# Mixture of experts: VectorE turns the next expert's gathered rows between the second and the third group

## The chip, the cores and the metric

The kernel runs on one core of one Trainium2 chip. The metric is the time of one execution on the device in microseconds (us), lower is better. The core's engines run side by side, each with its own program in order: TensorE (PE) multiplies matrices, VectorE (DVE), ScalarE (ACT) and GpSimd (POOL) work on rows, SyncE (SP) issues most of the transfers, and 16 DMA engines move them. They meet at semaphores, on which an engine waits for a count.

## What is computed

One layer of a decoder: sparse attention and pooling over 536 rows, then 32 experts of which each row uses 4. Only the experts matter here:

```python
def expert_block(args):
    xe, e = args
    gu = xe @ w_gu[e] + b_gu[e]
    gate = jnp.minimum(gu[:, :D_EXPERT], SWIGLU_LIMIT)
    up = jnp.clip(gu[:, D_EXPERT:], -SWIGLU_LIMIT, SWIGLU_LIMIT)
    act = (up + 1.0) * gate * jax.nn.sigmoid(SWIGLU_ALPHA * gate)
    return act @ w_down[e] + b_down[e]
```

The result of each row is added, times its gate, to the row's sum. All of it is float32; D_EXPERT is 1024, so an expert's weights are 8 MB (gate and up) and 4 MB (down).

## The kernel before

The expert stage takes one expert after another, with room for 96 rows each, in three groups of 32 rows. For every expert these things happen:

- **Weights.** SP loads six pieces of 2 MB per expert. Gate-and-up piece 0 has two buffers, one in the ring and `ring_more`, in turn; pieces 1 to 3 and the two down pieces have one buffer each. So piece 0 of the next expert is loaded ahead (`gu_load`, L434), piece 1 waits until TensorE is done with the old piece 1 in its third group (`gu_free`), pieces 2 and 3 likewise, and the down pieces (`down_load`, L438) wait for `down_done`, which TensorE gives in the middle and at the end of its last step of the expert. SP issues all of them from one queue in program order.
- **TensorE.** Group 0, 1 and 2 of gate-and-up (`gu_step`, L1278), each over the eight depth steps, each ending with `round_done`; between group 0 and 1 the small `pick` (L1235) gives the row numbers of the next expert. Then `down_wide` (L1284) multiplies the rows of group 0 and 1 with the down weights, and waits for `actT_ready` of group 1. Then `down_rest` (L1290) does the rows of group 2, and waits for `actT_ready` of group 2. Group 0 of the next expert waits for `hTe_ready`, its turned rows, and at depth step 6 for gate-and-up piece 3.
- **VectorE.** `compare` (L1648), a shuffle of the bias (L1706), then `group(ne, 0)`, `slot_rows` (row numbers of the next expert, L1663, and its gates), `group(ne, 1)`, `group(ne, 2)`. A `group` adds the bias (L1685), clamps (L1687, L1688), waits for ScalarE's sigmoid, multiplies (L1691, L1694) and transposes into `actT` (L1697), which releases TensorE. Then `keep` copies the row numbers for the scatter (L1669), and `turn_rows` transposes the next expert's gathered rows into `hTe` in twelve instructions (L1676), after a wait for the gather, `gath`.
- **GpSimd.** When the row numbers are there it issues the gather of the next expert's 96 rows (L636) from memory into `xg`. It issues the scatter (L653) that adds an expert's result to memory after ScalarE has scaled it (L840, L844). `xg`, `hTe`, `gu_t` and the row numbers have two buffers each.

`gather`, `keep`, `turn_rows` and the waits for `scat` and `gath` are in `pair`, the loop over two experts, on VectorE's side; this order is written out by hand.

Of the kernel before, what the change touches and what calls it, by code (L numbers as in the profile page):

```python
# [48 lines left out]
NE, TOPE = 32, 4  # L49
# [26 lines left out]
def build_step(nc, xT, xnat, consts, g_mix, w_mt, w_v, w_mix, pool_scale, w_bra, w_brp, w_out,  # L76
# [4 lines left out]
    with ctx:  # L81
# [3 lines left out]
        def sem(name):  # L85
            return ctx.enter_context(nc.semaphore(name))
# [191 lines left out]
        def bank(n, w=512, at=0):  # L278
            return PSF[:, 512 * n + at:512 * n + at + w]
# [25 lines left out]
        S = {n: sem(n) for n in names}  # L305
# [3 lines left out]
        gath = [sem(f"gathered{n}") for n in range(2)]  # L309
# [1060 lines left out]
        def _(dve):  # L1370
# [269 lines left out]
            def last_rows():  # L1640

                L(dve.scalar_tensor_tensor(out=idx_t[0:CAP], in0=iota_e[0:CAP, 0:NTILE], scalar=-float(P),
                                           in1=idx_f[0:CAP].broadcast_to([CAP, NTILE]), op0=ALU.mult, op1=ALU.add))
                dve.tensor_tensor(back[0:CAP], iota_row[0:CAP].unsqueeze(1).broadcast_to([CAP, NTILE, P]),
                                  idx_t[0:CAP].unsqueeze(2).broadcast_to([CAP, NTILE, P]), ALU.is_equal).then_inc(S["back_ready"], 1)

            def compare(e, u):
                dve.tensor_tensor(cmpm[u], iota_b.unsqueeze(1).broadcast_to([P, NTILE, CAP]),  # L1648
                                  posv[:, :, bass.ds(e, 1)].broadcast_to([P, NTILE, CAP]), ALU.is_equal).then_inc(S["cmp_ready"], 1)

            def slot_rows(nsel, u, taken=None, floats=False):

                dve.wait_ge(S["slot_ready"], nsel)
                sl = bank(6, 6, 400 + 8 * u)
                dve.scalar_tensor_tensor(out=unused[u][0:CAP], in0=trash[0:CAP], scalar=sl[0:CAP, 2:3], in1=trash[0:CAP], op0=ALU.mult, op1=ALU.subtract)\
                    .then_inc(S["unused_done"], 1)
                dve.wait_ge(S["unused_done"], 2 * nsel - 1)
                dve.scalar_tensor_tensor(out=unused[u][0:CAP], in0=sl[0:CAP, 1:2], scalar=-float(P), in1=unused[u][0:CAP], op0=ALU.mult, op1=ALU.add)\
                    .then_inc(S["unused_done"], 1)
                dve.wait_ge(S["unused_done"], 2 * nsel)  # L1660
                if floats:
                    L(dve.tensor_tensor(idx_f[0:CAP], sl[0:CAP, 0:1], unused[u][0:CAP], ALU.subtract))
                dve.tensor_tensor(idx_i[u][0:CAP, :], sl[0:CAP, 0:1], unused[u][0:CAP], ALU.subtract).then_inc(S["idx_ready"], 1)  # L1663
                if taken is not None:
                    dve.wait_ge(S["y_ready"], taken)
                    spread_gates(sl[:, 3:6], u)

            def keep(u):
                dve.tensor_copy(idx_y[u][0:CAP, :], idx_i[u][0:CAP, :]).then_inc(S["idx_kept"], 1)  # L1669

            def turn_rows(u):

                rows = xg[u].rearrange("p (k x) -> p k x", k=KD)
                for g in range(CAP // GRP):
                    for q in range(4):
                        ins = dve.transpose(hTe[u][32 * q:32 * q + 32, :, GRP * g:GRP * g + GRP],  # L1676
                                            rows[GRP * g:GRP * g + GRP, :, 32 * q:32 * q + 32])
                ins.then_inc(S["hTe_ready"], 1)

            def group(ne, g):  # L1680

                gu, sg, a = gu_t[g % 2], sg_t[g % 2], act_t[g % 2]
                n = ne * ROUNDS + g + 1
                dve.wait_ge(S["round_done"], n)
                dve.tensor_tensor(gu, bank(g), b_wide, ALU.add).then_inc(S["biased"], 1)  # L1685
                dve.wait_ge(S["biased"], n)
                dve.tensor_scalar(gu[:, 0:QW], gu[:, 0:QW], 7.0, None, ALU.min).then_inc(S["clamp_done"], 1)  # L1687
                dve.tensor_scalar(gu[:, QW:SEG], gu[:, QW:SEG], 7.0, -7.0, ALU.min, ALU.max).then_inc(S["up_full"], 1)  # L1688
                dve.wait_ge(S["clamp_done"], n)
                dve.wait_ge(S["sig_done"], n)  # L1690
                dve.tensor_tensor(gu[:, 0:QW], gu[:, 0:QW], sg, ALU.mult).then_inc(S["gated"], 1)  # L1691
                dve.wait_ge(S["up_full"], n)
                dve.wait_ge(S["gated"], n)
                dve.scalar_tensor_tensor(out=a, in0=gu[:, QW:SEG], scalar=1.0, in1=gu[:, 0:QW], op0=ALU.add, op1=ALU.mult)\  # L1694
                    .then_inc(S["act_full"], 1)
                dve.wait_ge(S["act_full"], n)
                dve.transpose(actT[:, :, GRP * g:GRP * g + GRP], a.rearrange("p (k x) -> p k x", k=KD)).then_inc(S["actT_ready"], 1)  # L1697

            def pair(b, i, first=False, last=False):
                for u in range(2):  # L1700
                    e = i * 2 + u
                    ne = b * NE + e
                    compare(e + 1, 1 - u)
                    dve.wait_ge(S["b_rows_in"], (ne + 1) * 16)
                    dve.sem_inc(S["may"], 1)
                    dve.stream_shuffle(b_wide, b_rows, [0] * GRP).then_inc(S["b_wide_done"], 1)  # L1706
                    dve.wait_ge(S["b_wide_done"], ne + 1)
                    group(ne, 0)
                    slot_rows(b * SELS + e + 2, 1 - u, taken=ne + 1, floats=last and u == 0)
                    group(ne, 1)  # L1710
                    group(ne, 2)

                    dve.wait_ge(S["idx_ready"], b * SELS + e + 2)
                    if u == 0:
                        dve.wait_ge(scat[1], (b * (NE // 2) + i + (1 if first else 0)) * 16)
                    else:
                        dve.wait_ge(scat[0], (b * (NE // 2) + i + 2) * 16)
                    keep(1 - u)
                    if u == 0:
                        dve.wait_ge(gath[1], (b * (NE // 2) + i + 1) * 16)  # L1720
                    else:
                        dve.wait_ge(gath[0], (b * (NE // 2 + 1) + i + 2) * 16)
                    dve.sem_inc(S["may"], 1)
                    if not (last and u == 1):
                        turn_rows(1 - u)
                    if last and u == 0:
                        last_rows()
                    if last and u == 1:
                        dve.sem_inc(S["hTe_ready"], 1)
                        dve.wait_ge(S["gates_set"], ne + 1)  # L1730
                        dve.wait_ge(S["wide_done"], ne + 1)
                        dve.tensor_scalar(y_last[0:64, 512:D], bank(3)[64:P], gate_a[u][64:P], None, ALU.mult)
                        dve.wait_ge(S["down_done"], ne * 2 + 2)
                        for j in range(2, 4):
                            ins = dve.tensor_scalar(y_last[64:CAP, QW * j:QW * j + QW], bank(4, QW)[GRP * j:GRP * j + GRP],
                                                    gate_b[u][GRP * j:GRP * j + GRP], None, ALU.mult)
                        ins.then_inc(S["y_rest"], 1)

            def experts(b, first=False):
                compare(0, 0)  # L1740
                if first:
                    gates()
                else:
                    slot_rows(b * SELS + 1, 0, taken=b * NE + 1)
                dve.wait_ge(S["idx_ready"], b * SELS + 1)
                keep(0)
                with dve.Fori(0, NE // 2 - 1 if first else NE // 2) as i:
                    pair(b, i, first)

            def last_pair():  # L1750
                pair(0, NE // 2 - 1, True, True)
# [129 lines left out]
```

## Time and profile before

| | |
|---|---|
| median of 3 runs | 1596.66 us (1596.02 to 1598.54) |
| the profiled execution, its time | 1597.36 us |
| span in its trace, first to last instruction | 1595.5 us |
| TensorE busy | 1538.9 us, 96% of the span |
| VectorE busy | 771.4 us, 48% |
| ScalarE busy | 278.6 us, 17% |
| mean granted TensorE clock | 0.99 |
| the stage of the experts | from about 534 to 1572 us of the span |
| moved in that stage | about 400 to 410 GB/s in each slice |

A view of busy time says which engine has little room; a view of waits says who in fact waited for whom. In the timeline one row is one or several like instructions of one engine with start and length, and in brackets at its end the idle time of the engine just before and what ended it.

### The profile page before, as it was taken

The numbers are of one execution on the slowest core, as the hardware profiler recorded it, in microseconds if no ns is written. First come the engines' busy times: TensorE is split into PE (matmuls) and PEld (weight loads), VectorE is DVE, ScalarE is ACT, GpSimd is POOL, SyncE is SP. The second block draws the span as 40 slices with busy tenths as digits, with TensorE's granted clock in tenths as the row PEclk, the third lists the DMA queues.
The fourth block names the chain that finished last, engine by engine and source line by source line (L and its number), as shares of the span: only waits on it lengthen the run. The fifth ranks groups of instructions, "written<-read, shape, count | busy, mean of one in ns | idle before, by whom it ended". The sixth has DMA issues, their size and how long they took to land.

```text
span 1595.5 us, 32865 instructions
## 1 busy us (share of the span) xinstructions
PE 1538.9 (96%) x13183; PEld 710.6 (45%) x13183; DVE 771.4 (48%) x2023; ACT 278.6 (17%) x553; POOL 202.9 (13%) x269
## 2 busy tenths in 40 slices
PE   9999999999999899999999999999999999999996
PEld 7677487787745333333333333333333333333332
DVE  4359638605523553445444453445344544445344
ACT  2310020006211111111211121111111121112113
POOL 3634310015100000000000000000000000000000
PEclk9999999999999799999999999999999999999998
DMA  7455755723262599999999999999999999999992
GB/s 242 156 173 182 257 168 186 251 60 120 93 289 76 199 410 410 401 400 410 411 404 401 402 409 406 403 395 410 408 398 400 406 407 403 405 401 412 406 389 109
DMA packets 70669, 505.26 MB, mean 317 GB/s; under 512 B 12530, under 2 KB 12978, under 8 KB 45387
## 3 DMA queue, kind: packets, MB, share of 16 engines
q1 hardware_dynamic: 60338, 484.79, 76.3%
q0 software_dynamic: 10272, 19.72, 5.0%
q8 instruction: 34, 0.56, 0.1%
q14 instruction: 25, 0.20, 0.0%
HBM read 491.08 MB, written 21.98 MB: 322 GB/s over the span
## 4 chain that ended last, share of the span: by engine, by line
PE 63%; DMA 32%; DVE 1%; issue 1%; ACT 1%; POOL 1%; SPq 0%; DVEq 0%; POOLq 0%; ACTq 0%
PE PS L1278 32%; DMA weight_ring<-w_gu 31%; PE PS L893 16%; PE PS L1202 3%; PE PS L944 2%; PE PS L1009 2%; PE PS L995 1%; PE PS L1059 1%; PE PS L958 1%; POOL weight_ring L601 1%; PE PS L1235 1%; PE PS L1104 0%; PE PS L1284 0%; DMA region_x<-xT 0%; PE PS L1126 0%
## 5 line engine op out<-in xcount | busy, mean ns | idle before, releaser
L1278 PE MATMUL PS<-weight_ring,region_experts 128*32 128x512 f32 x5376 | 599.6, 594 | 26.2 <-DMA weight_ring<-w_gu 25.9
L1278 PEld LDWEIGHTS PS<-weight_ring,region_experts 128*32 128x32 f32 x5376 | 170.2, 110 | 422.6 <-issue 365.9
L1685 DVE TENSOR_TENSOR region_experts<-PS,region_w 128x512 f32<-128x512 f32 x96 | 66.4, 692 | 485.3 <-PE PS L1278 485.3
L1284 PE MATMUL PS<-weight_ring,act_turned 128*32 128x512 f32 x2048 | 225.6, 592 | 0.0
L893 PE MATMUL PS<-region_x,region_w 128*128 128x260 f32 (+1 forms) x928 | 209.4, 385 | 1.0 <-DVE region_x L1495 1.0
L893 PEld LDWEIGHTS PS<-region_x,region_w 128*128 128x128 f32 x928 | 175.4, 190 | 32.9 <-issue 4.6
L1676 DVE STREAM_TRANSPOSE region_experts<-region_x 32x256 f32<-32x256 f32 x372 | 161.4, 434 | 4.7
L824 ACT ACTIVATE region_experts<-region_experts 128x256 f32<-128x256 f32 x96 | 40.0, 417 | 636.6 <-DVE region_experts L1687 636.6
L1284 PEld LDWEIGHTS PS<-weight_ring,act_turned 128*32 128x32 f32 x2048 | 66.7, 110 | 153.0 <-issue 153.0
L653 POOL DMA_INDIRECT y_acc<-region_x,idx_y x31 | 44.9, 1448 | 680.0 <-ACT region_x L844 658.0
L1290 PE MATMUL PS<-weight_ring,act_turned 128*32 128x256 f32 x2048 | 116.4, 379 | 0.0
L1290 PEld LDWEIGHTS PS<-weight_ring,act_turned 128*32 128x32 f32 x2048 | 66.7, 110 | 57.5 <-issue 19.1
L1278 PE MATMUL PS<-ring_more,region_experts 128*32 128x512 f32 x768 | 91.6, 594 | 0.0
L636 POOL DMA_INDIRECT region_x<-h_rows,idx_i x33 | 32.8, 992 | 334.3 <-DVE idx_i L1663 259.4
L1423 DVE MAX8 smalls<-weight_ring 8x8 f32<-8x1025 f32 (+4 forms) x96 | 71.6, 746 | 3.2
L840 ACT ACTIVATE region_x<-PS,smalls 64x512 f32<-64x512 f32 x62 | 42.3, 683 | 169.9 <-PE PS L1284 169.5
L1424 DVE MATCH_REPLACE8 weight_ring<-smalls,weight_ring 8x1025 f32<-8x1025 f32 (+4 forms) x96 | 69.9, 728 | 0.0
L844 ACT ACTIVATE region_x<-PS,smalls 32x256 f32<-32x256 f32 x124 | 57.6, 464 | 63.3 <-PE PS L1290 62.1
L1691 DVE TENSOR_TENSOR region_experts<-region_experts 128x256 f32<-128x256 f32 x96 | 40.9, 426 | 33.9 <-ACT region_experts L824 33.9
L1202 PE MATMUL PS<-weight_ring,region_h 128*128 128x512 f32 x128 | 55.6, 594 | 1.5 <-DVE region_h L1534 1.5
L893 PE MATMUL PS<-weight_ring,region_w 128*128 128x260 f32 x224 | 51.1, 385 | 0.0
L893 PEld LDWEIGHTS PS<-weight_ring,region_w 128*128 128x128 f32 x224 | 42.1, 190 | 9.6 <-issue 3.4
(269 smaller groups left out, 1093.9 us busy)
## 6 DMA issues: line engine op xcount, KB each, us to landing
weight_ring<-w_gu SPq DMA_DIRECT2D x112, 2048.0 KB, 13.2
weight_ring<-w_down SPq DMA_DIRECT2D x64, 2048.0 KB, 14.8
ring_more<-w_gu SPq DMA_DIRECT2D x16, 2048.0 KB, 23.0
region_w<-w_mt SPq DMA_DIRECT2D x33, 512.0 KB, 4.3
weight_ring<-cache_kT SPq DMA_DIRECT2D x64, 256.0 KB, 4.2
weight_ring<-cache_v SPq DMA_DIRECT2D x64, 256.0 KB, 4.0
weight_ring<-w_out SPq DMA_DIRECT2D x2, 2048.0 KB, 10.1
weight_ring<-bias_strip SPq DMA_DIRECT2D x1, 2560.0 KB, 12.1
```

Source lines behind the costliest of these rows:

```text
L653: po.indirect_dma_start(y_acc, bass.IndirectOffsetOnAxis(ap=idx_y[u][0:CAP, :], axis=0), ysc[u][0:CAP], None, bounds_check=NQ - 1, oob_is_ ...
L840: act.activation(ysc[u][0:64, 512 * h:512 * h + 512], bank(3)[64 * h:64 * h + 64], ACT.Copy, scale=gate_a[u][64 * h:64 * h + 64])
L844: ins = act.activation(ysc[u][64:CAP, QW * j:QW * j + QW], bank(4, QW)[GRP * j:GRP * j + GRP], ACT.Copy, scale=gate_b[u][GRP * j:GRP * j + ...
L893: mm = pe.matmul(PB[j % 2][:, a, 0:width], lhs(k), rhs(k)[:, width * a:width * a + width], start=(k == 0), stop=(k == nk - 1))
L1202: mm = pe.matmul(PB[(J_WO + n) % 2][:, a, :], sga[:, k, rows_of(t)], wo[a][:, k, :], start=(k == 0), stop=(k == KD - 1))
L1278: mm = pe.matmul(bank(g)[GRP * q:GRP * q + GRP], hTe[u][:, k, GRP * g:GRP * g + GRP], weights(k // 2, u)[:, k % 2, SEG * q:SEG * q + SEG], ...
L1284: mm = pe.matmul(bank(3)[GRP * j:GRP * j + GRP], actT[:, kk, GRP * g:GRP * g + GRP], w_dn[:, kk, 512 * h:512 * h + 512], start=(kk == 0), ...
L1290: mm = pe.matmul(bank(4, QW)[GRP * j:GRP * j + GRP], actT[:, kk, 64:CAP], w_dn[:, kk, QW * j:QW * j + QW], start=(kk == 0), stop=(kk == KD ...
L1423: L(dve.max(out=max8[0:rows], in_=sc))
L1424: L(dve.match_replace(out=sc, in_to_replace=max8[0:rows], in_values=sc, imm_value=TAKEN))
L1676: ins = dve.transpose(hTe[u][32 * q:32 * q + 32, :, GRP * g:GRP * g + GRP], rows[GRP * g:GRP * g + GRP, :, 32 * q:32 * q + 32])
L1685: dve.tensor_tensor(gu, bank(g), b_wide, ALU.add).then_inc(S["biased"], 1)
```

## The change

In VectorE's program of `pair`, the wait for the gather of the next expert's rows (`gath`), the count on `may` and `turn_rows` move from behind `group(ne, 2)` and `keep` to between `group(ne, 1)` and `group(ne, 2)`. The wait for the scatter (`scat`), `keep` and what follows stay behind group 2. No instruction is added or removed, and no other engine's program changes.

```diff
                     group(ne, 1)
-                    group(ne, 2)
-
-                    dve.wait_ge(S["idx_ready"], b * SELS + e + 2)
-                    if u == 0:
-                        dve.wait_ge(scat[1], (b * (NE // 2) + i + (1 if first else 0)) * 16)
-                    else:
-                        dve.wait_ge(scat[0], (b * (NE // 2) + i + 2) * 16)
-                    keep(1 - u)
                     if u == 0:
                         dve.wait_ge(gath[1], (b * (NE // 2) + i + 1) * 16)
                     else:
@@ -1723,6 +1715,14 @@
                     dve.sem_inc(S["may"], 1)
                     if not (last and u == 1):
                         turn_rows(1 - u)
+                    group(ne, 2)
+
+                    dve.wait_ge(S["idx_ready"], b * SELS + e + 2)
+                    if u == 0:
+                        dve.wait_ge(scat[1], (b * (NE // 2) + i + (1 if first else 0)) * 16)
+                    else:
+                        dve.wait_ge(scat[0], (b * (NE // 2) + i + 2) * 16)
+                    keep(1 - u)
                     if last and u == 0:
                         last_rows()
```

## Rows read from the trace of the kernel before

**Rows 1.** The page: the granted clock and the rate in 40 slices.
```profile
PEclk9999999999999799999999999999999999999998
...
GB/s 242 156 173 182 257 168 186 251 60 120 93 289 76 199 410 410 401 400 410 411 404 401 402 409 406 403 395 410 408 398 400 406 407 403 405 401 412 406 389 109
```
**Rows 2.** The chain that ended last, in order of time: start us, us, what.
```profile
831.82 1.92 PE PS L1278 x16
...
1043.44 15.82 DMA weight_ring<-w_gu
...
1545.96 1.92 PE PS L1278 x16
```
**Rows 3.** Waits of PE from 560 to 1560 us: total us, times, longest.
```profile
PE PS L1278 <- DMA weight_ring<-w_gu: 25.9, 31, 1.5
```
**Rows 4.** The timeline of one expert: start us, us, engine, line, op.
```profile
1033.48 0.98 POOL L636 DMA_INDIRECT region_x<-h_rows,idx_i  x1 [8.11 <-DVE idx_i L1663]
...
1039.00 0.45 DVE L1697 STREAM_TRANSPOSE act_turned<-region_experts 128x256 f32<-128x256 f32 x1
...
1043.31 0.69 DVE L1685 TENSOR_TENSOR region_experts<-PS,region_w 128x512 f32<-128x512 f32 x1 [3.86 <-PE PS L1278]
...
1045.87 0.45 DVE L1697 STREAM_TRANSPOSE act_turned<-region_experts 128x256 f32<-128x256 f32 x1
...
1046.27 5.36 DVE L1676 STREAM_TRANSPOSE region_experts<-region_x 32x256 f32<-32x256 f32 x12
...
1049.50 0.13 PEld L1290 LDWEIGHTS PS<-weight_ring,act_turned 128*32 128x32 f32 x4 [0.30 <-issue]
...
1052.04 2.06 SPq L438 DMA_DIRECT2D weight_ring<-w_down  x2
...
1053.17 0.35 PEld L1278 LDWEIGHTS PS<-weight_ring,region_experts 128*32 128x32 f32 x8
...
1059.31 1.92 PE L1278 MATMUL PS<-weight_ring,region_experts 128*32 128x512 f32 x16 [0.59 <-DMA weight_ring<-w_gu]
```
**Rows 5.** Line L636, all 33 gathers: issue to landing.
```profile
DMA to landing us min/median/max: 4.3/10.0/10.9
```
**Rows 6.** Line L636, the gather issued at 547.5 us.
```profile
L636 POOL DMA_INDIRECT region_x<-h_rows,idx_i x1: 985/985/985, 547.5 to 547.5; - x1
...
DMA to landing us min/median/max: 4.3/4.3/4.3
```
**Rows 7.** Line L636, the gather issued at 1552.4 us, the last.
```profile
L636 POOL DMA_INDIRECT region_x<-h_rows,idx_i x1: 977/977/977, 1552.4 to 1552.4; - x1
...
DMA to landing us min/median/max: 5.7/5.7/5.7
```
**Rows 8.** Line L434, gate-and-up piece 0 ahead of the gather of rows 4.
```profile
L434 SPq DMA_DIRECT2D weight_ring<-w_gu x1: 333/333/333, 1022.1 to 1022.1; - x1
...
DMA to landing us min/median/max: 22.5/22.5/22.5
```
**Rows 9.** Line L434, gate-and-up piece 1 issued at 553.8 us.
```profile
L434 SPq DMA_DIRECT2D weight_ring<-w_gu x1: 332/332/332, 553.8 to 553.8; - x1
...
DMA to landing us min/median/max: 9.2/9.2/9.2
```
**Rows 10.** Line L434, gate-and-up piece 1 issued at 1040.0 us.
```profile
DMA to landing us min/median/max: 9.4/9.4/9.4
```
**Rows 11.** Timeline at the end: the first matmul of the final stage.
```profile
1574.87 5.37 PE L1365 MATMUL PS<-region_x 128*128 128x512 f32 x8 [2.47 <-issue]
```
**Rows 12.** Stretches: us; PE, PEld, DVE, ACT, POOL busy; clock, DMA share, GB/s.
```profile
552.00:553.00 1.00, 1.00 (x16) 0.27 (x9) 0.86 (x3) 0.00 (x0) 0.00 (x0) 1.00 0.00 0
1573.00:1574.00 1.00, 0.00 (x0) 0.00 (x0) 0.45 (x1) 0.98 (x2) 0.00 (x0) 1.00 0.03 8
1575.00:1576.00 1.00, 1.00 (x2) 0.49 (x3) 0.00 (x0) 0.00 (x0) 0.00 (x0) 0.51 0.09 16
1578.00:1579.00 1.00, 1.00 (x3) 0.46 (x2) 0.41 (x1) 0.00 (x0) 0.00 (x0) 0.78 0.00 0
```

More of the change, by code:

```diff
@@ L1710, in pair @@
                     group(ne, 1)
+                    if u == 0:
+                        dve.wait_ge(gath[1], (b * (NE // 2) + i + 1) * 16)
+                    else:
+                        dve.wait_ge(gath[0], (b * (NE // 2 + 1) + i + 2) * 16)
+                    dve.sem_inc(S["may"], 1)
+                    if not (last and u == 1):
+                        turn_rows(1 - u)
                     group(ne, 2)
@@ L1718, in pair @@
                     keep(1 - u)
-                    if u == 0:
-                        dve.wait_ge(gath[1], (b * (NE // 2) + i + 1) * 16)
-                    else:
[L1722 to L1725, printed above, removed]
                     if last and u == 0:
```

## The prediction

> **What bounds the kernel now.** I read the page first. The last 26 of its 40 slices are the experts; the transfers run there at about 400 to 410 GB/s and the granted clock is at its upper level (2.4 GHz) [rows 1]. So two resources look full, TensorE and the DMA engines, and the page can't say which one has room. The chain that ended last says it: in every expert it runs through 16 us of a gate-and-up load and then TensorE [rows 2]. From the first to the last of the chain's 23 pieces of that kind lie 1545.96 - 831.82 = 714.14 us for 22 experts, 32.46 us each. TensorE's own waits in this stage are one row only: 25.9 us in 31 times for gate-and-up piece 3, at depth step 6 of group 0, at most 1.5 us at once [rows 3]. That is 25.9 / 31 = 0.84 us per expert. TensorE's own work is thus 32.46 - 0.84 = 31.62 us per expert: it has 0.84 us of room and no more. Any new wait of TensorE eats this room first, and then lengthens the period.
>
> How much queueing is in the loads? Piece 1 of the next expert is issued at a fixed place of TensorE's third group. In the steady stage it lands 9.4 us after its issue [rows 10]. Once, at 553.8 us, it was issued while the DMA engines had been standing still (DMA share 0.00 at 552 us) [rows 12], and took 9.2 us [rows 9]. So the loads hardly wait in a queue at that point, and the DMA engines have only some tenths of a us to give back there.
>
> **The change, part by part.** Nothing is added or removed; a wait and twelve transposes (5.36 us in all) move ahead of group 2 of the same engine, which is in order.
>
> 1. What it takes away. `turn_rows` ended at 1046.27 + 5.36 = 1051.63 us, and TensorE takes its first weights of the next expert at 1053.17 us [rows 4]: the turned rows were 1.5 us early. Having them earlier is worth nothing. `keep`, `compare` and the shuffle of the bias follow as before; the down loads are issued on TensorE's counts alone [rows 4], and SP reaches its wait for the shuffle only behind them, so SP's queue gains and loses nothing from VectorE's order itself. GpSimd's scatter needs `keep`, which comes some us later, but it waits in any case for ScalarE's scaling after `down_rest`. ScalarE's sigmoid of group 2 comes later too, and ahead of its scaling of the down result; the scaling needs TensorE first.
>
> 2. What it adds: a wait for the gather with TensorE behind it. VectorE ends group 1 at 1039.00 + 0.45 = 1039.45 us. The gather was issued at 1033.48 us [rows 4]. The median of all gathers is 10.0 us to landing [rows 5], which gives 1043.5 us. Before the change nobody saw this, since VectorE came to the wait at 1046.27 us. After it VectorE stands idle for 1043.5 - 1039.45 = 4.0 us. Behind this wait on VectorE are the turn, then group 2, then `actT_ready` of group 2, for which TensorE waits ahead of `down_rest`.
>
> 3. The sum for one expert. Landing 1043.48; the turn 5.36 us: 1048.84; group 2 from its bias to the end of its transpose took 1045.87 + 0.45 - 1043.31 = 3.01 us [rows 4]: 1051.85; some 0.1 us for starts and counts between the parts: 1051.95. TensorE wants to take the first weights of `down_rest` at 1049.50 us [rows 4]. The new wait is 2.45 us. Of it 0.84 us lie in the room at step 6, where the load will have landed by then. What is left is 2.45 - 0.84 = 1.6 us per expert, if the gather keeps its 10.0 us.
>
> 4. Does it keep them? This is the unknown cost, and I bound it from both sides. The last gather, with no gate-and-up piece of a further expert queued ahead of it, took 5.7 us [rows 7], and one issued at 547.5 us, before the loads had closed up, took 4.3 us [rows 6]; either would leave no new wait at all (the wait is L - 7.55 for a gather of L us, from the sum above). The steady ones take 10.0. Ahead of the gather of rows 4 piece 0 was queued, which landed at 1022.1 + 22.5 = 1044.6 us [rows 8], 11.1 us behind the gather's issue. So the length of the gather seems to follow what is queued: from 4.3 us with nothing to 10.0 us with 11.1 us of queue, a slope of 5.7 / 11.1 = 0.5, and up to 1 if all of the queue has to drain. When the period becomes e us longer, the down loads and piece 0 follow a piece 3 that was issued on the old schedule, so the queue at the gather is about e us shorter. With slope s the extra time is e = 1.6 - s e, so e = 1.6 / (1 + s): 1.6 us at slope 0, 1.07 at 0.5, 0.8 at 1. I take 0.6, which is nearer to the measured slope than to the full one: e = 1.0 us. It isn't cumulative, since piece 1 is issued by TensorE's counts in every period and can't run further ahead than its 9.2 us from an idle start.
>
> 5. How often. The gathers with a long landing are those of experts 1 to 30; the first (4.3 us) and the last (5.7 us) let VectorE through, since the last lands near the end of group 1. That is 30 times 1.0 us = +30 us. The profiled execution took 1597.36 us with a span of 1595.5; it would become 1627.4. On the median, 1596.66 + 30 = 1626.7 us, 1.9% slower.
>
> **A rule set against the row.** The rows show a gather that takes 10.0 us among queued loads and 5.7 or 4.3 us with less [rows 5 to 7]. The Trainium skill ("DMA: Bandwidth & Descriptors", Queues, rings and completion order) states that each DMA engine goes round robin between the queue rows that have work, a packet at a time. By that rule the gather, on another queue than the weights, would alternate with them and not stand behind them, so its length would not depend on how much is queued as long as something is. That the last one took only 5.7 us while a down piece was still on its way speaks for a part of the rule's picture, and that the steady ones take 10.0 us speaks against all of it. Its result is the first rival.
>
> **The rivals.**
>
> - *The gather keeps its length* (slope 0): 1.6 x 30 = +48 us, 1645 us. For it: the median is 10.0 and the longest 10.9 us [rows 5], and the shift of the queue by 1 us is small. Against it: 4.3 and 5.7 us with shorter queues. This is what the rule of the skill above would give.
> - *TensorE's clock falls* at each new wait. At the end of the trace TensorE stands for 2.47 us [rows 11] and the granted clock is 1.00 at 1573 us, while it is idle, and 0.51 at 1575 us [rows 12], 1.2 GHz; the waits of up to 1.5 us among the experts [rows 3] left it at 2.4 GHz all through. The new wait is 0.84 + e = 1.8 us in my case and 2.45 in the first rival: between the two. If a wait costs 3.6 us at half speed (an estimate from the end: it is at 0.51 at 1575 us and back in the course of the stretch from 1578 us, which has 0.78 [rows 12]), that is 1.8 us of work lost. With the gather fixed, e = 1.6 + 1.8 = 3.4 us and 30 x 3.4 = +102 us, 1699 us. With slope 0.6 a longer period shortens the wait again to about 3.4 / 1.6 = 2.1 us of period, that is 0.84 + 2.1 - 1.8 = 1.1 us of wait, too short to lower the clock by rows 3; so it would flip between both, around 1.5 x 30 = +45 us, 1642 us.
> - *Not slower: the gather shrinks under the wait.* If the queue at the gather is the whole reason for 10.0 us and drains at once, a landing of 8.4 us gives a wait of 0.84 us, which the room at step 6 swallows whole. The change costs only the first experts' shift, 0 to 5 us: 1597 to 1602 us. It decides at L = 8.4 us. For it: 5.7 us in the last expert, where one load less is queued. Against it: the loads are re-issued by TensorE's counts, so the queue can't drain by more than the period grows.
> - *Faster.* It would need the 0.84 us at step 6 to shrink without a new wait, at most 25.9 us [rows 3]. Only a shift in how gather and loads mix could do it; no row shows one.
>
> **How the numbers follow.** My case (slopes from 0.4 to 1, clock kept) gives 24 to 34 us, with the jitter of the gathers 1616 to 1636 us; chance 0.48. The gather keeps its length, 1637 to 1652 us: 0.20. The clock falls at some or all waits, 1635 to 1700 us: 0.17. The wait is hidden, 1597 to 1602 us: 0.12, of which about 0.09 within 0.2% and 0.03 slightly above. Faster: 0.03. The range runs from 1603 to 1660 us: it leaves out the hidden case, the faster one and the worst of the clock. The chances by 0.2% (about what a measurement of this kernel tells from no change): faster 0.03, same 0.10, slower 0.87.
>
> **What would show it.** Right: a new row among TensorE's waits, `down_rest` (L1290) for VectorE's L1697, of about 1.8 us 30 times (54 us in all), while the wait for gate-and-up falls from 25.9 us to almost nothing; the period in the chain grows from 32.46 to about 33.5 us, and the chain runs through POOL's gather, VectorE's turn and group 2 instead of the load of piece 3. VectorE gets a wait of 3 to 4 us ahead of L1676. Step 4 shows in the gathers' landing: about 9.4 us by my case, 10.0 by the first rival, 8.4 or less by the third. A clock under 1.00 among the experts means the second. The forecast is wrong if the gather lands by 1041 us on the clock of rows 4 (7.5 us after issue): then no wait reaches TensorE. It is also wrong if L1697 of group 2 ends ahead of 1049.5 us for a reason that I have not seen.

## The result, and the profile after

The changed kernel takes 1611.03 us (median of 4, 1609.05 to 1612.44) against 1596.34 us before (median of 4): ratio 1.0092, 95% interval 1.0078 to 1.0106. That is 14.7 us slower, on the side that was forecast, inside the range, and half the size: 1626.7 us was forecast (+30).

TensorE's waits among the experts, the view of rows 3 (560 to 1560 us), for the kernel after (total us, times, longest):

```profile
PE PS L1290 <- DVE act_turned L1697: 34.8, 28, 2.8
```

It is one row again, and another one: the 25.9 us for gate-and-up piece 3 [rows 3] are gone, and 34.8 us for the turned activations of group 2 have come. VectorE's side, from all waits of the same stretch:

```profile
DVE region_experts L1676 <- DMA region_x<-h_rows,idx_i: 99.2, 30, 5.0
...
PEld PS L1290 <- DVE act_turned L1697: 61.1, 29, 3.7
PE PS L1290 <- DVE act_turned L1697: 34.8, 28, 2.8
```

So VectorE stands 3.3 us per expert (99.2 / 30) ahead of the turn, for the gather. The second and third row are the same wait of TensorE seen twice: its weight load waits 61.1 us, but its matmuls stand for only 34.8 us. The load normally goes ahead of the matmuls: in the kernel before, the first weights of `down_rest` are taken at 1049.50 us [rows 4] and its first matmul starts 0.43 us later:

```profile
1049.93 3.64 PE L1290 MATMUL PS<-weight_ring,act_turned 128*32 128x256 f32 x64
```

One expert after the change in the timeline, to be laid beside [rows 4]:

```profile
1039.43 0.98 POOL L636 DMA_INDIRECT region_x<-h_rows,idx_i  x1 [7.09 <-DVE idx_i L1663]
...
1044.86 0.45 DVE L1697 STREAM_TRANSPOSE act_turned<-region_experts 128x256 f32<-128x256 f32 x1
...
1048.50 5.37 DVE L1676 STREAM_TRANSPOSE region_experts<-region_x 32x256 f32<-32x256 f32 x12 [3.19 <-DMA region_x<-h_rows,idx_i]
1048.92 7.05 PE L1284 MATMUL PS<-weight_ring,act_turned 128*32 128x512 f32 x64
1053.90 0.69 DVE L1685 TENSOR_TENSOR region_experts<-PS,region_w 128x512 f32<-128x512 f32 x1
...
1056.46 0.45 DVE L1697 STREAM_TRANSPOSE act_turned<-region_experts 128x256 f32<-128x256 f32 x1
...
1056.96 3.18 PEld L1290 LDWEIGHTS PS<-weight_ring,act_turned 128*32 128x32 f32 x64 [1.90 <-DVE act_turned L1697]
1056.96 3.66 PE L1290 MATMUL PS<-weight_ring,act_turned 128*32 128x256 f32 x64 [1.00 <-DVE act_turned L1697]
```

The chain of work runs as the forecast had it: gather, turn, group 2, `down_rest`. The chain that ended last, in order of time (start, us, what):

```profile
828.14 3.66 PE PS L1290 x64
...
1039.43 8.92 DMA region_x<-h_rows,idx_i
...
1516.05 3.66 PE PS L1290 x64
```

Between the first and the last of these lie 21 experts: 687.91 / 21 = 32.76 us, against 32.46 [rows 2]. The gathers (issue to landing, all 33, the view of rows 5):

```profile
DMA to landing us min/median/max: 2.5/8.9/10.5
```

The gather fell from 10.0 [rows 5] to 8.9 us. Ahead of the next gather the down pieces are queued. The first of the two in this expert, before:

```profile
L438 SPq DMA_DIRECT2D weight_ring<-w_down x1: 333/333/333, 1052.0 to 1052.0; - x1
...
DMA to landing us min/median/max: 13.3/13.3/13.3
```

and after:

```profile
L438 SPq DMA_DIRECT2D weight_ring<-w_down x1: 333/333/333, 1059.1 to 1059.1; - x1
...
DMA to landing us min/median/max: 9.0/9.0/9.0
```

It lands 4.3 us sooner: the transfers are less queued up than before. (The medians of the two pages, 14.8 and 9.1 us, can't be compared: before, both pieces of an expert have a landing, 13.3 and 16.8 us here, and after only the first has one.)

At last the clock. Twice `down_rest` took 5.35 us in place of 3.66; one of the two in the timeline, and the stretch around it (us; PE, PEld, DVE, ACT, POOL; granted clock; DMA share, GB/s):

```profile
1351.66 5.35 PE L1290 MATMUL PS<-weight_ring,act_turned 128*32 128x256 f32 x64 [2.33 <-DVE act_turned L1697]
...
1350.00:1355.00 5.00, 3.34 (x44) 1.85 (x48) 2.56 (x7) 1.43 (x3) 0.00 (x0) 0.80 1.01 429
```

After a wait of 2.33 us the granted clock was at its lower level for part of this stretch, and the step took 1.69 us longer.

### The profile page after: what moved, and what is told of

The parts are those of the page before. It is cut to its first block, busy times and chain, and to the rows that moved or that the text cites. A ratio compares the mean times of both kernels' runs of the same rounds, so it can differ in the third digit from the quotient of the medians.

```text
span 1609.5 us, 32895 instructions
## 1 busy us (share of the span) xinstructions
PE 1543.3 (96%) x13183; PEld 711.6 (44%) x13183; DVE 772.6 (48%) x2023; ACT 278.6 (17%) x553; POOL 202.9 (13%) x269
## 4 chain that ended last, share of the span: by engine, by line
PE 56%; DVE 18%; DMA 17%; issue 5%; ACT 2%; POOL 1%; DVEq 0%; POOLq 0%; SPq 0%; ACTq 0%
PE PS L1278 17%; DMA region_x<-h_rows,idx_i 16%; PE PS L893 16%; DVE region_experts L1676 8%; PE PS L1290 7%; PE PS L1202 3%; DVE region_experts L1685 2%; PE PS L944 2%; PE PS L1009 2%; PE PS L1284 2%; DVE region_experts L1694 2%; DVE region_experts L1691 2%; ACT region_experts L824 1%; DVE region_experts L1687 1%; PE PS L995 1%
## 5 line engine op out<-in xcount | busy, mean ns | idle before, releaser
L1676 DVE STREAM_TRANSPOSE region_experts<-region_x 32x256 f32<-32x256 f32 x372 | 161.8, 435 | 103.9 <-DMA region_x<-h_rows,idx_i 99.2
L1290 PE MATMUL PS<-weight_ring,act_turned 128*32 128x256 f32 x2048 | 120.4, 388 | 34.8 <-DVE act_turned L1697 34.8
L1290 PEld LDWEIGHTS PS<-weight_ring,act_turned 128*32 128x32 f32 x2048 | 65.0, 112 | 103.3 <-DVE act_turned L1697 61.1
L636 POOL DMA_INDIRECT region_x<-h_rows,idx_i x33 | 32.8, 993 | 305.8 <-DVE idx_i L1663 231.9
```

What stands on the lines that cost most here:

```text
L1290: mm = pe.matmul(bank(4, QW)[GRP * j:GRP * j + GRP], actT[:, kk, 64:CAP], w_dn[:, kk, QW * j:QW * j + QW], start=(kk == 0), stop=(kk == KD ...
```

## The experiments

All ratios are to the kernel before, on the same chip, with 95% intervals.

**Wait alone.** The wait for the gather stands ahead of group 2, the transposes behind `keep`:

```diff
                     dve.sem_inc(S["may"], 1)
-                    if not (last and u == 1):
-                        turn_rows(1 - u)
                     group(ne, 2)
...
                     keep(1 - u)
+                    if not (last and u == 1):
+                        turn_rows(1 - u)
```

> Only the wait for the gather stands ahead of group 2; the twelve transposes stay behind keep. My theory (the loss is the new wait of TensorE ahead of down_rest, and that needs wait and turn together): group 2 ends about 5.4 us earlier than with the change, at landing + 3 us, some 4 us ahead of the end of down_wide; no wait of TensorE on L1697, ratio to before 1.000 (within 0.2%). Rival A (making VectorE stand for the gather is what costs, the turn is free): 1.009 as with the change. Rival B (the order of VectorE's work itself changes nothing but the mix of transfers): between 1.000 and 1.009 with no wait on L1697.

Measured: 1.0003 (0.9991 to 1.0014), TensorE's waits as before, the gather at 10.3 us:

```profile
PE PS L1278 <- DMA weight_ring<-w_gu: 24.7, 29, 1.4
...
DVE region_experts L1685 <- DMA region_x<-h_rows,idx_i: 121.2, 26, 5.3
```

VectorE stood longer for the gather than with the change (121 us) and it cost nothing. Standing alone isn't the price; rival A falls.

**Turn alone.** The transposes stand ahead of group 2 and read rows that are already there, those of another expert, so that the result isn't the layer's; the wait for the gather stands behind `keep`. Against the kernel before:

```diff
                     group(ne, 1)
+                    if not (last and u == 1):
+                        turn_rows(1 - u, src=u)
                     group(ne, 2)
...
                     dve.sem_inc(S["may"], 1)
-                    if not (last and u == 1):
-                        turn_rows(1 - u)
```

> The twelve transposes stand ahead of group 2 but read the other buffer, whose rows landed an expert ago, so that they don't wait; the wait for the gather stands behind keep. The experts' input rows are thus those of another expert, the work is the same in amount. My theory: group 2 starts at about 1039.45 + 5.4 = 1044.9 us on the clock of rows 4 and ends at 1047.9, 2 us ahead of the end of down_wide: no new wait, ratio 1.000. Rival (5.4 us of transposes ahead of group 2 cost by themselves): up to 1.009.

Measured: 0.9997 (0.9988 to 1.0006), and TensorE's only wait among the experts is 25.9 us for gate-and-up. So 5.4 us of transposes ahead of group 2 cost nothing either. It takes both, one behind the other.

**Eight of twelve transposes.** `turn_rows` for the first two groups of 32 rows ahead of group 2, for the third behind `keep`:

```diff
-                        turn_rows(1 - u)
+                        turn_rows(1 - u, 0, 2)
                     group(ne, 2)
...
                     keep(1 - u)
+                    if not (last and u == 1):
+                        turn_rows(1 - u, 2)
```

> With the wait for the gather ahead of group 2, eight of the twelve transposes ahead of it and four behind keep. The ready time of group 2 comes 1.8 us earlier for the same landing. My theory (wait of TensorE = landing time L - 7.95 us with twelve, so L - 9.75 with eight; the room at step 6 takes 0.84 us): at L of 10 us a wait of 0.2 to 0.3 us, all of it inside the room, ratio 1.000, the gathers back at about 10 us. Rival (the gathers land at 8.9 us because they share less with the loads for another reason than TensorE's wait): L stays at 8.9 us. Rival (loss in proportion to the transposes moved): 1.006.

Measured: 0.9990 (0.9981 to 0.9999). The waits of TensorE among the experts:

```profile
PE PS L1290 <- DVE act_turned L1698: 15.4, 26, 1.2
PE PS L1278 <- DMA weight_ring<-w_gu: 5.9, 13, 0.8
```

Small waits for group 2 have taken the place of those for the load, 21.3 us in all against 25.9. The gather is back at 10.2 us. So the gather's length doesn't hang on VectorE waiting for it early, but on how long TensorE waits. The loss isn't in proportion to what is moved: two thirds of the turn cost nothing, the last third all.

**Row numbers earlier, with and without the change.** `slot_rows` goes ahead of group 0, the gates' sums stay behind it:

```diff
+                    slot_rows(b * SELS + e + 2, 1 - u, floats=last and u == 0)
                     group(ne, 0)
-                    slot_rows(b * SELS + e + 2, 1 - u, taken=ne + 1, floats=last and u == 0)
+                    next_gates(1 - u, ne + 1)
                     group(ne, 1)
```

> The change as it is, but slot_rows (the row numbers, which let GpSimd issue the gather) goes ahead of group 0; the gates' sums stay behind group 0. The gather is issued about 3 us earlier. If a gather's length were fixed (8.9 to 10 us), it lands 3 us earlier and TensorE's wait of about 1.1 us is gone: ratio to before 1.000. If it lands when the queued loads have drained, whatever its issue, L grows by up to 3 us and the ratio stays at 1.009. My theory is between: with L following the queue at a slope of 0.5 to 1, it lands 0 to 1.5 us earlier: ratio 1.000 to 1.006. ScalarE's sigmoid and group 0 come 0.5 us later, which is hidden.

> The kernel before with slot_rows ahead of group 0, as the control of the run with the change. Nothing waits for the gather there, so an earlier gather brings nothing: ratio 1.000, the gathers' length near 10.4 us as in the changed one (if an earlier issue alone lengthens it). If it is 1.0014 too, the small loss of that run is the earlier row numbers' own, not the turn's.

Measured: 1.0014 (1.0003 to 1.0026) with the change, 1.0014 (1.0003 to 1.0026) without. The gather's median is 10.4 us in both. With an earlier gather the change costs nothing beyond its control. Its waits:

```profile
PE PS L1278 <- DMA weight_ring<-w_gu: 17.9, 28, 1.1
PE PS L1290 <- DVE act_turned L1700: 4.9, 11, 1.4
```

This is the remedy, were the turn wanted at this place. The 0.14% that stay belong to the earlier row numbers; what they cost there was not looked into.

**A fixed wait for TensorE, in three sizes.** The kernel with the turn alone, with memsets of the target tile ahead of the turn, each waiting for the one before:

```diff
+                        for m in range(5):
+                            dve.memset(hTe[1 - u], 0.0).then_inc(S["pad_done"], 1)
+                            dve.wait_ge(S["pad_done"], ne * 5 + m + 1)
                         turn_rows(1 - u, src=u)
```

> As the run with the transposes alone (they read rows that landed an expert ago, the wait for the gather stands behind keep), with five memsets of the target tile ahead of them, some 0.7 to 0.8 us each, one behind the other. So TensorE waits ahead of down_rest for a length that doesn't hang on the gather: group 2 ready at about 1039.45 + 4 + 5.4 + 3 = 1051.9 us on the clock of rows 4, 1.8 us behind the end of down_wide. My theory (a wait of TensorE shortens the queue, and with it the gather): the gathers' median falls from 10 to 9 us or less though nothing waits for them, the landing of the down pieces from 14.5 us to 9 or less, the wait for gate-and-up piece 3 goes to zero; period + 1.0 us: ratio 1.018. Rival (the gather is shorter with the change only since something waits for it, or by its place): L stays at 10 us here. The input rows of the experts are others than they should be.

> The fixed wait with four memsets instead of five: each memset is 0.92 us from start to start in the run with five, where TensorE waited 2.35 us every time, so 2.35 - 0.92 = 1.43 us here, 31 times 44 us. If TensorE's wait alone is what costs, less the 25.9 us of waits for gate-and-up that go away: 44 - 26 = 18 us and some 0.2 us per wait for its restart, ratio 1.011 to 1.015. Rival (the queue decides the period, not TensorE's wait): 1.00. Granted clock 1.00 throughout by my theory of the clock (falls only at waits of 2 us and more).

> The fixed wait with three memsets: 2.35 - 1.84 = 0.51 us each, 16 us in all, under the 0.84 us of room per expert. Theory: the wait for gate-and-up falls by as much, ratio 0.999 to 1.001, the gathers at 10 us. Rival (every wait of TensorE costs in full): 1.010.

Measured: 1.0344 (1.0330 to 1.0357) with five memsets, 1.0123 (1.0108 to 1.0139) with four, 0.9996 (0.9987 to 1.0005) with three. The first row is of five, waits of TensorE:

```profile
PE PS L1290 <- DVE act_turned L1697: 72.9, 31, 2.4
```

of four:

```profile
PE PS L1290 <- DVE act_turned L1697: 44.5, 31, 1.4
```

and of three:

```profile
PE PS L1290 <- DVE act_turned L1697: 15.8, 31, 0.5
PE PS L1278 <- DMA weight_ring<-w_gu: 2.6, 9, 0.4
```

Less the 25.9 us of the kernel before, the waits give the time for four and five. Four: 44.5 - 25.9 = 18.6 us against 1.23% = 19.6 us measured. Five: 72.9 - 25.9 = 47.0 us, and the clock fell in four of the 31 steps at some 1.6 us each, 53.4 us in all against 3.44% = 55 us. I had forecast 1.8 us for the wait with five; it was 2.35, since a memset took 0.92 us from start to start. Three doesn't fit the subtraction: 18.4 us of waits in place of 25.9 would be 7.5 us faster, and the interval allows at most 2 us. What shows is that nothing is lost. A part of the 7.5 us is that each wait costs something beside its idle time (0.15 us, an estimate from the lighter kernel below: 30.4 us faster for 25.9 us of waits gone, (30.4 - 25.9) / 31), and here many experts have two short ones; the rest is open.

The gathers, for which nothing waits in these kernels, with five, with four, and with three memsets:

```profile
DMA to landing us min/median/max: 2.3/8.7/10.1
```

```profile
DMA to landing us min/median/max: 3.3/8.6/9.8
```

```profile
DMA to landing us min/median/max: 4.1/9.9/11.1
```

That is what the experiment was for: a wait of TensorE makes the gather shorter, not the other way round. It happens somewhere between waits of 0.5 and 1.4 us, on both sides of the 0.84 us of room, and at 2.35 us it is no shorter than at 1.4.

How the queue gets shorter shows in the run with four memsets, where every expert waits alike and takes 33.01 us. The first down piece of the first expert and that of the fourth:

```profile
L438 SPq DMA_DIRECT2D weight_ring<-w_down x1: 328/328/328, 570.2 to 570.2; - x1
...
DMA to landing us min/median/max: 10.3/10.3/10.3
```

```profile
L438 SPq DMA_DIRECT2D weight_ring<-w_down x1: 333/333/333, 669.4 to 669.4; - x1
...
DMA to landing us min/median/max: 8.7/8.7/8.7
```

Those between take 9.5 and 9.2 us, and from the fourth on it stays at 8.5 to 8.9 us nearly to the end. So it falls from expert to expert, by 1.6 us in three, and 33.01 - 32.46 = 0.55 us more per expert makes 1.65 us in three.

**Fewer bytes to load.** Down piece 1 loads only half of its columns:

```diff
-                sp.dma_start(W6[:, slot(c):slot(c + 1)], src).then_inc(r_full[c], 16)
+                n = RING // 2 if c else RING
+                sp.dma_start(W6[:, slot(c):slot(c) + n], src[:, 0:n]).then_inc(r_full[c], 16)
```

> The kernel before, in which down piece 1 loads only half of its columns (1 MB less of 12 per expert; the product with the other half uses old numbers). The loads are no longer what ends the wait at step 6: period 31.6 us, ratio 0.984 (25.9 us less). With less queued, the gather lands in under 9 us by my theory (L follows the queue); rival (L is set by alternation of the two queues): it stays near 10 us as long as loads are in flight.

> The changed kernel with the same lighter down piece 1. Theory (L follows the queue): L under 8 us, TensorE doesn't wait for L1697, the time is that of the light kernel before within 0.2% (ratio 0.984). Rival (L fixed at 9 to 10 us by alternation): waits of 1 to 2 us in 30 experts, none of them inside any room: 30 to 60 us above the light kernel before, ratio 1.003 to 1.02.

Measured: before 0.9809 (0.9795 to 0.9823), which is 30.4 us and more than the 25.9 expected; with the change 0.9826 (0.9812 to 0.9840); the medians are 2.1 us apart. The product is that of old numbers for half of a down piece, so this is no version of the layer. TensorE's matmuls wait for no load in either, and with the change

```profile
PE PS L1291 <- DVE act_turned L1698: 1.1, 2, 1.0
```

is all that is left of the 34.8 us. The gathers took mostly 7 to 8 us in both (medians 7.6 and 7.5). With 1 MB less in the queue the same program text costs next to nothing.

**Eight transposes and early row numbers together**, the sum of two of the edits above:

> Candidate: eight of twelve transposes ahead of group 2 (0.999 by itself) with the row numbers ahead of group 0 (1.0014 by itself). The gather lands some 2.5 us earlier, so TensorE doesn't wait for group 2; what is left is the wait for gate-and-up as before. Theory: 1.000 to 1.001, and the gain of the eight alone, if it was one, came from its small waits. Rival (the turn's place gains 0.1% by itself): below 1.000.

Measured: 1.0004 (0.9995 to 1.0013), with 25.6 us of waits for gate-and-up and none for group 2. So the turn's place gains nothing by itself. Of the versions that do the whole work none gains more than eight transposes alone, 0.9990, and its interval ends at 0.9999.

## Why the prediction was wrong in size

*Bound and place: right.* TensorE had 0.84 us of room per expert; the fixed waits show it directly: no loss at 0.51 us, and at 1.43 us a loss of 19.6 / 31 = 0.63 us, about what lies above the room. The wait came at `down_rest`, in the chain of gather, turn and group 2, and the wait for gate-and-up went away. Both halves are needed, as the two runs with one half each show.

*Step 1: right.* Nothing was gained from earlier rows, and neither the transposes alone nor the wait alone changed the time.

*Step 3, the sum for one expert: mis-sized by 0.4 us.* I measured the new wait from 1049.50 us, when TensorE loads the first weights of `down_rest`. But that load runs ahead, and the matmuls of `down_rest` start only at 1049.93. In the profile after, one wait is 1.90 us for the weight load and 1.00 us for the matmuls. I then took from it the room of 0.84 us, which is a wait of matmuls: two measures in one subtraction. Over 27 experts of the profile after, the wait of the matmuls is the gather's length less 7.95 us, within some 0.1 us in most, where I had 7.55. This is 0.4 x 30 = 12 us.

*Step 4, the gather's length: wrong, in that the queue gets shorter by no more than the period grows and that this isn't cumulative.* I let the gather shrink by at most 1 us for each us by which the period grows, and took 9.4 us. With four memsets the period grew by 0.55 us, the first down piece landed after 8.7 us where the kernel before had 13.3, and the gather shrank by 1.4 to 8.6, more than twice the bound. For each us by which the queue got shorter the gather gave 1.4 / 4.6 = 0.3 us, even less than the 0.5 that I had read; it is the queue that I had wrong. It gets shorter in every expert anew, as the run with four memsets shows. My explanation, argued and not tested alone: before, the loads set the period (TensorE waits for piece 3 in 31 experts); once TensorE's own work and its new wait take longer than that, each expert's loads end a little sooner before the next ones are issued, until little is left of the queue. In the changed kernel the mean wait was 34.8 / 30 = 1.16 us, so the gather counts as 7.95 + 1.16 = 9.1 us, 0.3 us less than I took, or 9 us in 30 experts.

*Together*: 30 - 12 - 9 = 9 us, with the lengths as measured. (By the forecast's own formula the 0.4 us alone would have made e = 1.2 / 1.6 = 0.75 and the sum 22 us.) It is the excess of waits in the profile, 34.8 - 25.9 = 8.9 us. Twice 1.69 us of lowered clock were not in the sum: 3.4 us, in all 12.3. In the traces, `down_rest` of the last expert starts at 1568.76 us before and 1582.82 after, 14.1 us later, and 2.0 us of these were there when the first gather of the loop was issued, ahead of anything that the change moves: at 547.5 us before [rows 6], and after

```profile
L636 POOL DMA_INDIRECT region_x<-h_rows,idx_i x1: 985/985/985, 549.5 to 549.5; - x1
```

This issue lies between 545.7 and 550.8 us in the profiles of all kernels here, so I don't count the 2.0 us as the change's. What is left is 14.1 - 2.0 = 12.1 us, which the waits and the clock account for. The medians differ by 14.7 us, the two profiled executions by 14.0.

*Step 5: right for VectorE, two too many for TensorE.* The first gather and the last let VectorE through, and 30 times it waited. TensorE waited 28 times: two gathers, of 7.9 and 6.5 us, were short enough.

*The rivals.* The fixed gather did not come: it took 8.9 us. The Trainium skill ("DMA: Bandwidth & Descriptors", Queues, rings and completion order) has each DMA engine go round robin between queue rows with work. What the runs show is a gather of 10 us among full queues, 8.6 with TensorE waiting, and 7 to 8 with 1 MB less to load, all with loads in flight; a length that doesn't hang on the queue isn't seen, though the runs don't say in what order the engines took the packets. The clock came in a small way: after 2 of the 5 waits above 2 us in the changed kernel (2.33 and 2.10, but not 2.83, 2.24, 2.16), and after 4 of 31 of 2.35 us. The hidden wait was nearer than its 0.12: with 7.95 in place of 7.55 it decides at 8.8 us, and the median gather of 8.9 us makes a wait of 0.95 us, 0.1 above the room. What costs is a few long gathers: the five waits above 2 us are 11.7 of the 34.8 us. A wait below the room does give back, since TensorE no longer waits for a load: the expert without a wait behind the one of 2.33 us took 31.4 us, 1.1 less than 32.46. But a wait can't fall below zero, and a long one has no such end.

## What to carry to other kernels

Before a wait is moved up in an in-order engine's program, look what stands behind it: here neither the wait nor the work behind it cost anything alone, and together they overran the next engine's need by a microsecond. When room is subtracted from a new wait, take both from the same row of the same engine, matmul to matmul, not weight load to matmul. And a transfer's length read in a full queue is not a constant: it fell by 1.3 to 1.4 us when the engine that frees the buffers waited longer than its room, since the queue got shorter from expert to expert.

## What the runs showed of the hardware

- The gather (96 rows of 4 KB) took 10.0 us among the loads of the kernel before, 8.6 to 8.7 us when TensorE waited 1.4 to 2.35 us per expert, some 7.5 us with 11 MB in place of 12 per expert, and 10.4 us when issued about 2.6 us earlier. So an earlier issue was nearly all gained, which I hadn't expected of a queue.
- Behind TensorE's waits of 2.35 us, alike in 31 experts, the granted clock was lower in 4 only; each of these cost 1.5 to 1.6 us. No wait of 1.75 us or less was followed by a lower clock among the experts.
